# Transposes of the spatial gating weights: ahead of the first conditioning group, or inside the first input projection chunk

**Profiler page.** How to read it: one execution, slowest core, us unless ns; L and a number is a source line. 1 busy time by engine, 2 the same in 40 slices (tenths; PEclk the granted TensorE clock), 3 DMA queues, 4 the chain that set the end, 5 groups by cost and what they waited for, 6 DMA issues and landing times.

```text
span 1985.6 us, 21780 instructions
## 1 busy us (share of the span) xinstructions
PE 1780.0 (90%) x8475; PEld 1196.7 (60%) x8476; DVE 812.6 (41%) x1008; ACT 672.9 (34%) x747; POOL 284.8 (14%) x104
## 2 busy tenths in 40 slices
PE   3898789999999968977999889998899988999984
PEld 1566477777778867456884258843688335666521
DVE  1237433222133353437871058810687105555202
ACT  2322432111222344435760047600475003545001
POOL 0100011100101120012330014300143001222000
PEclk8998899999999988988999999999999998999998
DMA  8770214544432231024999999989999996777795
GB/s 334 268 276 1 85 64 153 202 176 170 170 147 68 83 106 64 26 71 154 350 362 329 395 348 358 374 318 395 346 362 362 327 395 252 235 245 240 274 395 198
DMA packets 194748, 470.27 MB, mean 237 GB/s; under 512 B 8457, under 2 KB 34034, under 8 KB 188018
## 3 DMA queue, kind: packets, MB, share of 16 engines
q1 hardware_dynamic: 191474, 463.32, 64.6%
q10 hardware_dynamic: 3200, 5.96, 0.9%
HBM read 468.18 MB, written 1.07 MB: 236 GB/s over the span
## 4 chain that ended last, share of the span: by engine, by line
PE 51%; issue 29%; DMA 8%; DVE 5%; POOL 4%; ACT 3%; DVEq 0%; SPq 0%; ACTq 0%; POOLq 0%
PE PS L259 11%; PE PS L261 11%; PE PS L260 11%; DMA raw<-in_moe_w_out_dram 6%; POOL low L240 4%; PE PS L1988 3%; PE PS L2000 3%; PE PS L1627 2%; PE PS L454 1%; DMA work<-in_a_ws_dram 1%; PE PS L2011 1%; PE PS L577 1%; PE PS L1961 1%; DVE low L240 1%; PE PS L1963 1%
## 5 line engine op out<-in xcount | busy, mean ns | idle before, releaser
L240 DVE TENSOR_TENSOR low<-raw,high 128x2048 fp32r<-128x2048 f32 (+2 forms) x226 | 460.3, 2052 | 380.7 <-ACT high L232 377.4
L232 ACT ACTIVATE high<-raw 128x2048 fp32r<-128x2048 f32 (+1 forms) x226 | 428.8, 1900 | 458.1 <-PE PS L261 313.1
L240 POOL TENSOR_TENSOR low<-raw,high 128x1024 fp32r<-128x1024 f32 (+1 forms) x75 | 249.1, 3322 | 1378.6 <-ACT high L232 1378.6
L259 PE MATMUL PS<-high,ah 128*128 128x512 f32 (+2 forms) x918 | 369.9, 403 | 19.3 <-DVE al L1457 7.4
L260 PE MATMUL PS<-low,ah 128*128 128x512 f32 (+2 forms) x918 | 359.4, 391 | 0.0
L261 PE MATMUL PS<-high,al 128*128 128x512 f32 (+2 forms) x918 | 359.2, 391 | 0.0
L1988 PE MATMUL PS<-raw,work 128*64 128x512 f32 (+1 forms) x1120 | 236.0, 600 | 24.2 <-DMA raw<-in_moe_w_in_dram 23.5
L259 PEld LDWEIGHTS PS<-high,ah 128*128 128x128 f32 x918 | 175.6, 191 | 94.1 <-issue 33.6
L261 PEld LDWEIGHTS PS<-high,al 128*128 128x128 f32 x918 | 175.4, 191 | 36.6
L260 PEld LDWEIGHTS PS<-low,ah 128*128 128x128 f32 x918 | 175.8, 192 | 32.4
L1988 PEld LDWEIGHTS PS<-raw,work 128*64 128x64 f32 (+1 forms) x1120 | 63.1, 130 | 160.6 <-issue 95.6
(11 more groups left out here) (282 smaller groups left out, 1553.0 us busy)
## 6 DMA issues: line engine op xcount, KB each, us to landing
raw<-in_moe_w_in_dram SPq DMA_DIRECT2D x224, 1024.0 KB, 8.0
raw<-in_moe_w_out_dram SPq DMA_DIRECT2D x112, 1024.0 KB, 8.3
raw<-in_ada_w_dram SPq DMA_DIRECT2D x48, 1024.0 KB, 7.8
raw<-in_ffn_w_in_dram SPq DMA_DIRECT2D x22, 1024.0 KB, 5.1
raw<-in_ffn_w_out_dram SPq DMA_DIRECT2D x11, 1024.0 KB, 6.3
raw<-in_ab_w_in_dram SPq DMA_DIRECT2D x8, 1024.0 KB, 7.1
raw<-in_ab_w_out_dram SPq DMA_DIRECT2D x4, 1024.0 KB, 7.2
raw<-in_mla_w_o_dram SPq DMA_DIRECT2D x4, 1024.0 KB, 5.0
```

The lines of the kernel that those rows point to most:

```text
L232: act.activation(high[n % SPL][:, 0:width], raw[u % RAW][:, 0:width], ACT.Copy).then_inc(high_made, 1)
L240: eng.tensor_tensor(low[n % SPL][:, c0:c1], raw[slot(n) % RAW][:, c0:c1], high[n % SPL][:, c0:c1].bitcast(F32), ALU.subtract).then_inc(low ...
L259: pe.matmul(o, sh, mh, start=start, stop=False)
```

**Starting point.**

| what | value |
|---|---|
| median of 3 runs | 1982.35 us (1981.36 to 1987.61) |
| the profiled execution | 1987.38 us, its span 1985.6 us |
| TensorE matmuls busy (PE) | 1780.0 us, 90% |
| VectorE (DVE), ScalarE (ACT), GpSimd (POOL) busy | 812.6, 672.9, 284.8 us |
| DMA | 470.27 MB, mean 237 GB/s |
| mean granted TensorE clock | 0.96 |

**Reference program.**

```python
act_lat = jax.nn.silu(c)
act_ctx = jax.nn.silu(c_ctx)[None, :]
for layer in range(DEPTH):
    mod_lat = jnp.split((act_lat @ ada_w[layer] + ada_b[layer])[:, None, :], 6, axis=-1)
    mod_ctx = jnp.split((act_ctx @ ada_w[layer] + ada_b[layer])[:, None, :], 6, axis=-1)
    h_lat = modulate(x, g_pre_mix[layer], mod_lat[0], mod_lat[1])
    h_ctx = modulate(ctx, g_pre_mix[layer], mod_ctx[0], mod_ctx[1])
    ...
# in the mixer of layer 0
u_l, v_l, q_l, k_l, val_l = jnp.split(h_lat @ w_in, cuts, axis=-1)
...
# in the spatial gating
mixed = jnp.einsum('gij,bnjgc->bnigc', ws, vc) + bs.T[:, :, None]
return u * mixed.reshape(bsz, n, A_WIDTH)
```

**Modification.** The wait for the spatial weights and their four transposes leave the head of TensorE's program and stand in the first projection chunk, ahead of the products of its third token block. The wait for VectorE's copy goes from ahead of the normed tokens to ahead of the fourth token block. On VectorE the copy moves behind the chunks of the normed tokens, ahead of the low parts of the second and third projection units.

```diff
@@ VectorE
             pre_dve(dve, link)
-            dve.wait_ge(s["ws_turned"], 1)
-            dve.tensor_copy(wsT, PS[:, 3, :].rearrange("p (g i) -> p g i", g=4)).then_inc(s["ws_ready"], 1)
             vector_low(dve, 0)
             rows_copy(dve, 0, 4)
             cols_take(dve, 0, 7)
...
             dve.wait_ge(s["cols_ready"], 1)
             pre_dve_chunks(dve, 0)
+            dve.wait_ge(s["ws_turned"], 1)
+            dve.tensor_copy(wsT, PS[:, 3, :].rearrange("p (g i) -> p g i", g=4)).then_inc(s["ws_ready"], 1)
             for n in (1, 2):
                 vector_low(dve, n)
@@ TensorE
             pe.wait_ge(s["vec_ready"], 1)
-            pe.wait_ge(s["mixc_loaded"], 64)
-            for g in range(4):
-                last = pe.transpose(PS[:, 3, g * P:(g + 1) * P], work[:, 10240 + g * P:10240 + (g + 1) * P], ident)
-            last.then_inc(s["ws_turned"], 1)
             for a in range(8):
                 ada(a, 4)
             ada_turn(0, 7)
 
 
-            pe.wait_ge(s["ws_ready"], 1)
             pe.wait_ge(s["cols_taken"], 1)
             pre_pe(pe, 0)
             for ch in range(4):
...
                     for b in range(NB):
+                        if kh == 0 and ch == 0 and b == NB - 2:
+                            pe.wait_ge(s["mixc_loaded"], 64)
+                            for g in range(4):
+                                last = pe.transpose(PS[:, 3, g * P:(g + 1) * P], work[:, 10240 + g * P:10240 + (g + 1) * P], ident)
+                            last.then_inc(s["ws_turned"], 1)
+                        if kh == 0 and ch == 0 and b == NB - 1:
+                            pe.wait_ge(s["ws_ready"], 1)
```

**Outcome.** About level: a run takes 0.24% less time than it did.

| | kernel before | changed kernel |
|---|---|---|
| median | 1983.82 us (20 runs) | 1980.08 us (20 runs) |
| ratio | | 0.9976, 95% interval 0.9966 to 0.9985 |
| span of the profiled execution | 1985.6 us | 1980.7 us |
| mean granted TensorE clock | 0.96 | 0.962 |

The changed kernel is faster by 0.24%, about 4.8 us (3.0 to 6.7 us by the interval); the two medians are 3.7 us apart. One launch of it took 6170.73 us, and the ratio leaves it out.

The account below looks back on a forecast made before the run. The prediction took the kernel, where the change acts, to be bound by the supply of weights: 6.8 us sooner at the eighth block less 0.65 for the transposes, about 6.2, so 1982.35 - 6.2 = 1976.2 us, range 1972.5 to 1980.5.

Parts of the forecast that it names:

- The chances: Whole kernel: 0.53 for faster by over 0.3%, 0.40 for within 0.3%, 0.07 for slower by over 0.3%.
- The mechanism: Head: first block runs near 15 us and frees its buffer, so next loads are queued before 28.0 us.
- The size of the head's gain: Eighth conditioning block: starts at 35.7 instead of 42.52 us, 6.8 us sooner, after 3.15 MB at roughly 420 GB/s.
- The price of the moved transposes: First projection chunk: the four transposes, 0.60 us at the full clock, cost about 0.65 us there.
- their copy would hide: First projection chunk: the copy of the transposes hides behind one token block of products.
- the clock would stay low in the conditioning blocks: Conditioning blocks: 1.94 us for eight matmuls stays; a high clock would gain some 2 us more.
- the shift would reach the end undiminished: From eighth block to kernel end: later loads follow TensorE's pace, so about 6.2 us arrives at the end.
- The fall-back that was named: Chunk or later stage: waits for weights give the earlier loads back, leaving 1983.3 us; no separate chance given.

**Why the prediction was right, and what it had wrong.**

The time forecast was 1976.2 us, with a range of 1972.5 to 1980.5; 1980.08 lies inside by 0.42 us, at its slow end. The forecast started from 1982.35 us, the median of three launches of the kernel before; over 20 launches it was 1983.82, which is 1.5 us of the miss of 3.9 us. The gain was forecast as 6.2 us and measured as about 4.8, with an interval of 3.0 to 6.7 us. The chances leaned to a gain of over 0.3%, and it was 0.24%, with an interval of 0.15% to 0.34%. The mechanism was right; that all of its small errors together stayed within the range is in part luck.

**The main cause is the wait for the spatial weights, by way of the buffers.** In the kernel before, TensorE's first work was the transposes of a load that landed last, at 28.6 us. Six conditioning blocks lay in all six buffers, none was freed, and the seventh load was issued only at 31.61 us; the link stood empty meanwhile. By its transfer rates the link lost about 5.6 us in this way (an estimate against 420 GB/s). The change lets the first block run at 14.43 us, the seventh load is issued at 16.42, and the eighth conditioning block, on which everything up to the input projection hangs, starts at 36.69 instead of 42.52 us. With only the wait put back ahead of the first block, and the transposes left in their new place, the kernel took 1983.21 us, ratio 1.0001 to the kernel before. With the old order and the waited-for loads issued first, it took 1977.02 us, ratio 0.9964. So the place of the transposes is not the gain; the wait was the loss. With TensorE free to start early but the seventh load held until 28.43 us, the eighth block started at 38.43, between the two, and the first chunk of the input projection at 53.34 instead of 51.41, though TensorE had done its first six blocks just as early. So the early arithmetic alone is not what gains at the head. In the kernel before, too, TensorE had done those six blocks and stood idle for 3.52 us until the next landed. Only the head shows this last step: as a whole, the kernel with the held load was as fast as the changed one (ratios 0.9975 and 0.9976 to the kernel before).

**The size of the head's gain was put too high, 6.8 us where 5.83 was measured.** The sum had the first batch moved at about 28.0 us, 7.5 us for the next three loads and 0.2 us to the start of the eighth block. The last of these was mis-sized. By slices of 1.5 us, the changed kernel has moved 9.92 MB, what the kernel before moved ahead of its pause, by 27.5 us, and 3.15 MB more by 35.2, 7.7 us later; yet the block starts at 36.69. In the kernel before, the same 13.07 MB had moved by 41.4, and it started at 42.52. So 1.4 and 1.1 us lie between the bytes and the start, where 0.2 was allowed; the loads queued behind may already share the link, but no run tests that. Part of the difference belongs to the execution: with the transposes done four times over further on, the same head had its eighth block at 36.28 us, 6.24 us ahead.

**The price of the moved transposes was put at 0.65 us and measured 0.44.** From the start of the chunk to its third token block it is 7.85 us before and 8.29 after; with the transposes done four times over it is 9.58. That their copy would hide was right: there is no idle time of TensorE in front of the fourth token block. That the clock would stay low in the conditioning blocks was right too: each of the first eight took 1.93 or 1.94 us in the changed kernel.

**That the shift would reach the end undiminished did not hold in the recorded execution of the changed kernel.** The launches alone do not show it, as the forecast gain of 6.2 us lies within the interval of the measured one. In the trace the clock took some of the lead and gave some back. Between the eighth block and the chunk, 5.83 us of lead became 5.16: the matmuls of the normed tokens began 5.88 us sooner (40.84 against 46.72), but by their pace the clock rose only about 4 us sooner, near 46.0 us against 49.9. Stretches of TensorE's granted clock, in the kernel before (columns: length, busy us and count of TensorE's matmuls, its weight loads, VectorE, ScalarE, GpSimd, then TensorE's clock, DMA share, GB/s):

```profile
47.00:50.00 3.00, 3.00 (x16) 3.00 (x16) 0.60 (x2) 0.56 (x1) 0.00 (x0) 0.52 1.02 431
50.00:53.00 3.00, 2.52 (x22) 2.32 (x21) 2.14 (x4) 2.71 (x6) 0.57 (x1) 1.00 0.99 390
```

and with only the wait put back, where the slow stretch was as long and the clock was recorded (the changed kernel's record begins later, but its matmuls took as long: 8.19 us for the first 48, against 8.22):

```profile
47.00:50.00 3.00, 3.00 (x16) 3.00 (x15) 0.69 (x2) 0.71 (x2) 0.00 (x0) 0.50 1.01 429
50.00:53.00 3.00, 3.00 (x23) 2.94 (x22) 2.09 (x4) 2.50 (x6) 0.40 (x1) 0.81 1.01 384
```

The matmuls there start at 46.72 before and 46.03 with the wait back, but the low level (0.50, 1.2 GHz) ends later, not sooner, so the earlier start bought only slow time. Something like it happens at the output projection of the first layer. Before, it starts at 242.20 with matmuls of 0.50 and then 0.40 us; in the changed kernel it starts slow:

```profile
237.17 0.79 PE L259 MATMUL PS<-high,ah 128*128 128x512 f32 x1 [0.93 <-DVE al L652]
237.76 0.63 PE L260 MATMUL PS<-low,ah 128*128 128x512 f32 x1
...
239.90 0.55 PE L259 MATMUL PS<-high,ah 128*128 128x512 f32 x1
```

The lead is 5.03 us there at the start (242.20 - 237.17). Six matmuls of 0.63 to 0.79 us later, the seventh product matmul starts at 239.90, against 243.69 before: 3.79 us are left. In the expert stage, which fills the second half of the kernel, the lead is 4.18 us at 1051 us (1051.19 against 1047.01 for the same copy of ScalarE) and 4.96 us near the end (1946.19 against 1941.23). That is what the spans differ by, 4.9 us. The Trainium skill, "TensorE: Matmul & The Clock Gate", section "What's actually happening", says that the chip's look at the engine's activity is not tied to the kernel's start, so that the point of change moves from run to run. The traces agree as far as they go. With the transposes done four times over, a program that is the same up to the third token block, the normed tokens took 9.87 us up to the chunk, about the 9.85 of the kernel before, where the changed kernel's execution took 10.57; its chunk stood 6.27 us ahead, its output projection started at once fast (0.50 us, at 235.85), and it was 6.24 us ahead at 1051 us and 6.09 near the end, though it carries 1.3 us of added transposes. So what the clock takes from the lead differs from one execution to the next and is no fixed price of the change. How it is spread over many launches was not measured.

**The fall-back that was named did not come about.** It was that the earlier loads would be given back by waits for weights further on, for 1983.3 us. The first wait for a projection weight even ended sooner: that weight landed 5.1 us after issue in the changed kernel's trace and 7.2 us after it before. For that difference of one load no cause was found.

**What to carry to other kernels.**

When the work behind a wait frees the buffers of a prefetch queue, price the wait by what it does to the loads and not by its own idle time: here TensorE stood idle for 17.0 us, and what that cost at the eighth block was 5.83 us, about the time for which the link stood empty. Look at when the next load is issued, and whether the link is still busy by then; sooner than that gains little. Let the consumer that frees buffers run first, or issue the small load that it waits for ahead of the big ones; here the second did at least as well, with no work moved at all. Expect an early gain of a few microseconds to arrive at the end only roughly, as the clock's low stretches do not move with the work, and compare more than one execution.

**What the runs showed that was not expected.**

Holding the seventh load until 28.43 us cost 1.93 us at the first chunk, and the kernel as a whole still took 1978.33 us, ratio 0.9975 to the kernel before, no slower than the changed kernel at 0.9976. Why it lost nothing is not shown. In its profiled execution the low-clock stretches near 1180 to 1200 us and 1420 to 1440 us, at 0.92 and 0.91 in the kernel before, are absent (1.00), and the lead over the kernel before grew from 2.0 us at 1051 us to 8.7 us near 1940. These two stretches alone say little: the first is absent in the changed kernel too, and the second with the wait put back, which gained nothing. Differences of 2 us at the head are smaller than what one execution can gain further on; the head has to be judged by its own landmarks in the trace, and even these moved by up to 1.1 us at the chunk between two executions of the same head.

A small transpose costs little inside dense matmuls: with twelve more of them added in the first projection chunk, that stretch grew by 1.29 us, about 0.11 us each at the high clock.
